# Moving four SiLU pieces of the convolution from the attention stage to the gate stage

## The chip, the cores and the metric

The kernel runs on the 8 NeuronCores of one Trainium2 chip. Each core computes one of the eight sequences of the batch, and no core waits for another. The metric is the device time of one execution in microseconds (us), which is that of the slowest core. Lower is better.

## The reference, cut to what matters

```python
h = rms_norm(x, g_norm_mix) * (1.0 + scale_m) + shift_m
q_a, kv_a, k_rope, conv_in, gate_logits = jnp.split(h @ w_in, IN_SPLITS, axis=-1)
...
y_a = mla_attention(q_nope, q_rope, k_nope, k_rope, v) @ w_attn_o   # 8 heads, 2048 x 2048 scores each
u, u_gate = jnp.split(conv_in, 2, axis=-1)
z = depthwise_conv(u * jax.nn.sigmoid(u_gate), w_dw, b_dw)          # 512 channels, width 31
z = jax.nn.silu(layer_norm(z, g_conv_ln, b_conv_ln))
y_b = z @ w_conv_out
merged = jax.nn.sigmoid(g_a) * y_a + jax.nn.sigmoid(g_b) * y_b
x = x + gate_m * (merged @ w_out)
...                                                                  # SwiGLU feed-forward, final RMSNorm
```

The change concerns the `silu` of `z`, 512 channels by 2048 positions. SiLU is computed as `y * (tanh(y) + 1)` with `y` half of the normalised value, so each piece needs one tanh on ScalarE (ACT) and one product on VectorE (DVE).

## The kernel before, in words

Activations lie channel by position, and the 2048 positions are four groups of 512 (`GT`, group index g). A projection is a `lin`: 8 or 4 matmuls of 128x512 that add up in one of the 8 banks of PSUM. The order of work is written out by `plan()`, and every engine walks the same list `T.order` and takes its own part of each label. Semaphores hold the engines together.

1. A front stage makes the normalised input, the convolution and its statistics. At its end the convolution's result `zc` lies in SBUF as 16 rows `k` of 128x512 f32, in a layout in which the partitions hold 32 channels by 4 phases of the position.
2. The attention stage is a list of 171 triples n. PE computes three score tiles `S(n)` (L1005) into three banks, ACT takes their exponentials in one 128x1536 instruction (L1210) into one of three `pT` buffers, and PE multiplies three tiles with the values, `PV(n)` (L1018). Two sets of three banks alternate, so `S(n+2)` waits for exponential n. Once per head (16 tiles) DVE takes a reciprocal (L1463) and a product (L1465), and PE has a query projection `qh` (L906). From the later part on, `mods` adds small matmuls (L878). Between the triples `plan()` puts the layer norm of the convolution, `zn` (DVE, three steps for each of 8 pieces j of two rows), and for the pieces j = 0 to 3 also `zt` (tanh, ACT, L1223) and `zy` (product, DVE, L1444). `zt` for these four writes into `tz[0]`, which is the buffer of two tiles `tt`.
3. The gate stage (`gates_apart`) begins after the last `PV`. For c = 0 to 7 it runs `ga`, `wao` for group 0 and `ga`, `wao` for group 1: a gate projection of 8 matmuls (L873), whose tanh is on ACT (L1144), and the attention output's of 4 matmuls, joined with the gate by DVE (L1472). Then it does the same for the other branch with `gb` and `wco`. `wco` reads the finished convolution branch `zs`. The pieces j = 4 to 7 of `zt` and `zy` stand in the first four rounds of this stage, with `tz[1]` in the space of the values, free once all `PV` are done. `LAST` gives these projections all eight banks in turn.
4. Then come the output projection `wo`, the feed-forward part and the same again for groups 2 and 3.

The product `zy` writes bf16 rows `zsP` in the phase layout. The SP queue moves them into the channel layout `zs` with 64 DMAs of 32 KB (L764): for each row k it waits for the product of its piece and issues four DMAs. Then it waits for all 64 (L766) and issues the residual input `x1`, eight DMAs of 512 KB (L771). PE waits for all 64 before its first `wco`:

```python
            for k in range(16):
                e.wait_ge(s["zsl"], k // 2 + 1)
                ...
                for f in range(4):
                    e.dma_start(out=zsg[...], in_=zsP[...]).then_inc(s["zsd"], 16)
            e.wait_ge(s["zsd"], 64 * 16)
...
                    if g == 0 and label[2] == 0:        # PE, label "wco"
                        e.wait_ge(s["zsd"], 64 * 16)
```

Weights of the gate stage and after are loaded by the POOL queue in order (L791).

Of the kernel before, what the change touches and what calls it, by code (L numbers as in the profile page):

```python
# [10 lines left out]
AF = mybir.ActivationFunctionType  # L11
# [4 lines left out]
NH = 8  # L16
DFF = 2816
NFF = DFF // 128
GT = 512
NG = S // GT  # L20
# [30 lines left out]
def tiles_of(n):  # L51

    return range(3 * n, min(3 * n + 3, NKT))
# [306 lines left out]
def plan():  # L360
    t = Table()
# [23 lines left out]
    def late(label, loads=()):  # L385

        t.order.append(label)
        placed(label, loads)
# [33 lines left out]
    def late_tile(label):  # L422
        n = t.ring("p", label, NTP)
        if n < NTP:
            freed = ("zsl", 4) if n < 2 else t.free(("pvh", NH * NG - 1)) if n == 2 else t.free(("qh", NG - 1, NH - 1))
            t.tile[("p", label)] = (n, freed)
        return n

# [4 lines left out]
    def gates_apart(a, b):  # L433

        for c in range(8):
            late(("ga", a, c), [("ga", 0, c), ("wa", 0, c)])
            late(("wao", a, c))
            if c < 4:
                t.order.append(("zt", 4 + c))
            late(("ga", b, c))  # L440
            late(("wao", b, c))
            if c < 4:
                t.order.append(("zy", 4 + c))
        for c in range(8):
            late(("gb", a, c), [("gb", 0, c), ("wc", 0, c)])
            late(("wco", a, c))
            late(("gb", b, c))
            late(("wco", b, c))
# [60 lines left out]
    def put(head, kt, label):  # L509
        at.setdefault((16 * head + kt) // 3, []).append((head, label))  # L510

    parts = [("zn", j, i) for j in range(8) for i in range(3)]
    for j in range(4):
        parts.insert(parts.index(("zn", j + 1, 0)) + 1, ("zy", j))
    for i, part in enumerate(parts):
        put(1 + i // 2, 4 if i % 2 == 0 else 13, part)
        if part[0] == "zn" and part[1] < 4 and part[2] == 2:
            put(1 + (i + 1) // 2, 14 if i % 2 == 0 else 5, ("zt", part[1]))
    for hd in range(2, NH):
        put(hd - 2, 11, ("qh", 0, hd))  # L520
    for g in range(1, NG):
# [46 lines left out]
def build_nc():  # L568
# [28 lines left out]
    def sb(name, shape, dtype):  # L597
        return nc.alloc_sbuf_tensor(name, list(shape), dtype)
# [17 lines left out]
    zc = U1f[:, 0:8192].rearrange("p (k n) -> p k n", k=16)  # L616
    zsP = U1[:, 0:16384].rearrange("p (k n) -> p k n", k=16)
# [25 lines left out]
    tta = sb("tt", [128, NT * GT], F32)  # L643
    tt = [tta[:, i * GT:(i + 1) * GT] for i in range(NT)]
    KVf = KV.bitcast(F32)
    part = [KVf[:, i * 4096:(i + 1) * 4096].rearrange("p (c n) -> p c n", c=8) for i in range(2)]
    tz = [tta[:, 0:2 * GT].rearrange("p (k n) -> p k n", k=2), KVf[:, 8192:9216].rearrange("p (k n) -> p k n", k=2)]
    rec = tt[2]
    tp = list(tt) + [wqt.bitcast(F32)[:, i * GT:(i + 1) * GT] for i in range(2)] + [qat.bitcast(F32)[:, :]]
    sqa = sb("sqa", [128, NSQ * GT], BF16)  # L650
# [22 lines left out]
    def bank(b, r0=0, r1=128, n=512):  # L673
        return PSB[r0:r1, b * 512:b * 512 + n]

    def hcol(g):

        return slice((g % 2) * GT, (g % 2 + 1) * GT)
# [14 lines left out]
    with contextlib.ExitStack() as stack:  # L693
        s = {n: stack.enter_context(nc.semaphore("s_" + n)) for n in names}
# [423 lines left out]
        def _(e):  # L1118
            def need(event):
                if event is not None:  # L1120
                    e.wait_ge(s[event[0]], event[1])
# [5 lines left out]
            def rstd(label, out, before, scale=1.0):  # L1127

                need(T.full(label))
                b = T.bank[label][0]  # L1130
                need(before)
                e.activation(out=out, in_=bank(b), func=AF.Ln, scale=scale, bias=epsc).then_inc(s["fr%d" % b], 1)
                need(T.free(label))
                if label == ("st2", NG - 1):
                    e.activation(out=bank(b), in_=out, func=AF.Exp, scale=-0.5).then_inc(s["rsp"], 1)
                    e.wait_ge(s["rsp"], 1)
                e.activation(out=out, in_=out, func=AF.Exp, scale=-0.5).then_inc(s["rs"], 1)
# [14 lines left out]
            for label in T.front:  # L1152
                kind = label[0]
                g = label[1] if len(label) > 1 else 0
                if kind == "xs":
                    c = label[2]
# [8 lines left out]
                elif kind == "h" and g == 1:  # L1165
                    c = label[2]
# [27 lines left out]
                elif kind == "cv":  # L1194
                    k = g
# [6 lines left out]
            for label in T.order:  # L1202
                kind, g = label[0], label[1]
                if kind == "S":
                    N = label[2]
                    w = 512 * len(tiles_of(N))
                    e.wait_ge(s["S"], N + 1)
                    if N >= NPT:
                        e.wait_ge(s["pv"], 3 * (N - NPT + 1))
                    e.activation(out=pT[N % NPT][:, 0:w], in_=PSB[:, 1536 * (N % 2):1536 * (N % 2) + w], func=AF.Exp,  # L1210
                                 scale=ATTN_SCALE).then_inc(s["exp"], 1)
                    if N == 1:
                        need(T.free(("cq",)))
                        e.activation(out=crs, in_=crs, func=AF.Ln).then_inc(s["cvr"], 1)
                        e.wait_ge(s["cvr"], 1)
                        e.activation(out=crs, in_=crs, func=AF.Exp, scale=-0.5).then_inc(s["cvr"], 1)
                elif kind == "zt":
                    e.wait_ge(s["zm"], 2 * g + 2)
                    if g:
                        e.wait_ge(s["zsl"], g)  # L1220
                    if g >= 4:
                        e.wait_ge(s["pv"], NKT)
                    e.activation(out=tz[g // 4], in_=zc[:, 2 * g:2 * g + 2, :], func=AF.Tanh).then_inc(s["zt"], 1)  # L1223
                elif kind in ("st1", "st2"):
                    rstd(label, rs[g % 2], NORM[label][1])
                elif kind == "nm":
                    c = label[2]
                    n = 32 + 8 * g + c
                    e.wait_ge(s["xh"], n + 17)
                    e.activation(out=m2T[:, c, hcol(g)], in_=xh[(n + 16) % NXH], func=AF.Identity, scale=gsT[:, 8 + c:9 + c],  # L1230
                                 bias=modT[:, 24 + c:25 + c]).then_inc(s["hw"], 1)
                elif kind in ("ga", "gb"):
                    if label == ("ga", 2, 0):
                        need(ADD[("d", 1, 6)])
                    tanh(label, "fr%d" % T.bank[label][0])
                elif kind == "g":
                    tanh(label, "tg")
                elif kind in ("wo", "d"):
                    need(T.free(label))
                    held = actT if kind == "wo" else m2T  # L1240
                    chunk = x1[:, label[2], hcol(g)]
                    e.activation(out=held[:, label[2], hcol(g)], in_=chunk, func=AF.Square).then_inc(s["sq"], 1)  # L1242
                    if kind == "d" and g == NG - 1 and label[2] in SIDE:
                        e.wait_ge(s["sq"], SQ[label][1])
                        e.activation(out=chunk, in_=chunk, func=AF.Identity, scale=vecs[:, V_GFIN + label[2]:V_GFIN + label[2] + 1]).then_inc(s["xg"], 1)
# [5 lines left out]
        def _(e):  # L1251
# [4 lines left out]
            def done(label):  # L1256
                return s["fr%d" % T.bank[label][0]]
# [48 lines left out]
            for half in range(2):  # L1306
                n = 9 * half
# [33 lines left out]
            for label in T.front:  # L1341
                kind = label[0]
                g = label[1] if len(label) > 1 else 0
                if kind == "xn":
                    c = label[2]
# [6 lines left out]
                elif kind == "h" and g != 1:  # L1352
                    c = label[2]
# [3 lines left out]
                elif kind == "glu":  # L1357
                    c = label[2]
# [6 lines left out]
                    i = T.tile[("t", ("ug", g, c))][0]  # L1365
# [19 lines left out]
                elif kind == "v":  # L1385
                    need(T.full(label))
                    if g == 0 and label[2] == 0:
                        e.wait_ge(s["zero"], 2)
                    e.tensor_copy(out=bass.AP(KV, VA + 768 * (4 * g + label[2]), [[KVW, 128], [192, 4], [128, 2], [1, 64]]),
                                  in_=bank(T.bank[label][0]).rearrange("p (a b d) -> p a b d", a=4, b=2)).then_inc(done(label), 1)  # L1390
                elif kind == "qn":
# [3 lines left out]
                    for i in range(2):  # L1395
                        qa = ("qa", g, i)
                        e.scalar_tensor_tensor(out=qans[g][:, i, :], in0=bank(T.bank[qa][0]), scalar=vecs[:, V_GQA + i:V_GQA + i + 1],
                                               in1=rs[0], op0=ALU.mult, op1=ALU.mult).then_inc(done(qa), 1)
                elif kind == "dg":
                    k = label[2]  # L1400
# [8 lines left out]
                elif kind == "cv":  # L1409
                    k = g  # L1410
# [14 lines left out]
            for label in T.order:  # L1425
                kind, g = label[0], label[1]
# [14 lines left out]
                                        scalar2=vecs[:, V_BLN + k:V_BLN + k + 1], op0=ALU.mult, op1=ALU.add).then_inc(s["zm"], 1)  # L1441
                elif kind == "zy":
                    e.wait_ge(s["zt"], g + 1)
                    e.scalar_tensor_tensor(out=zsP[:, 2 * g:2 * g + 2, 0:512], in0=tz[g // 4], scalar=1.0, in1=zc[:, 2 * g:2 * g + 2, :],  # L1444
                                           op0=ALU.add, op1=ALU.mult).then_inc(s["zsl"], 1)
                elif kind == "mods":
                    mods(g, 12 + 4 * g, 16 + 4 * g)
# [18 lines left out]
                elif kind in ("wao", "wco"):  # L1466
# [3 lines left out]
                    i = T.tile[("p", first)][0]  # L1470
# [8 lines left out]
                elif kind in ("wo", "d"):  # L1479
                    c = label[2]  # L1480
# [6 lines left out]
                elif kind == "nm":  # L1487
                    c = label[2]
                    n = 32 + 8 * g + c
# [4 lines left out]
                elif kind == "fx":  # L1494
                    c = label[2]
                    if c == 0 and g == NG - 1:
                        e.wait_ge(s["rsp"], 1)
                    elif c == 0:
                        need(NORM[("st2", g)][0])
                    e.scalar_tensor_tensor(out=x1[:, c, hcol(g)], in0=x1[:, c, hcol(g)], scalar=vecs[:, V_GFIN + c:V_GFIN + c + 1],  # L1500
                                           in1=rs[g % 2] if g < NG - 1 else bank(T.bank[("st2", g)][0]), op0=ALU.mult, op1=ALU.mult).then_inc(s["fx"], 1)
                elif kind == "g":
                    i = T.tile[("p", label)][0]
# [100 lines left out]
```

## Time and profile before

| | |
|---|---|
| time, median of 3 runs | 1157.25 us (1156.69 to 1158.59) |
| time of the profiled execution | 1157.64 us |
| span of its slowest core (core 4) | 1156.0 us |
| spans of the eight cores | 1148.3 to 1156.0 us |
| busy, PE / DVE / ACT / POOL | 1079.2 / 586.2 / 531.5 / 233.5 us |
| attention stage on core 4 | about 195 to 450.5 us |
| first gate half, `ga` and `wao` | about 450.5 to 492 us |
| second gate half, `gb` and `wco` | about 492 to 533.5 us |

The span runs from the first to the last instruction of a core, and the profiled execution's time is 1.6 us above the longest span. Times within the span are counted from its start. PE is the matmul engine TensorE, PEld its weight loads, which run beside the matmuls. Matmuls overlap in the records, so a matmul of 512 columns shows about 380 ns while one starts every 216 ns.

### The profile page before, as it was taken

Reading aid. Unit: us, or ns where it says so; the run is one execution under the profiler, and the core shown is the slowest. Engines: PE = TensorE matmul, PEld = TensorE weight load, DVE = VectorE, ACT = ScalarE, POOL = GpSimd, SP = SyncE. Lnnn points to the kernel's source line nnn. Section 1 sums busy time; section 2 is a strip of 40 time slices with the busy share of each in tenths; the row PEclk is TensorE's granted clock in tenths of the full one; section 3 lists DMA queues with packets and bytes.
Section 4 is the critical chain, followed back from the end, with each engine's and each line's share of the span. In section 5 each row is a group of like instructions: output and inputs, shape, how many; then the busy total and the mean of one; then the engine's idle time right before and its main releaser. Section 6 shows DMA issues by size and latency. Waiting matters only on the chain.

```text
span 1156.0 us, 16863 instructions; the slowest of 8 cores (1148.3 to 1156.0 us)
## 1 busy us (share of the span) xinstructions
PE 1079.2 (93%) x5181; PEld 483.1 (42%) x5284; DVE 586.2 (51%) x723; ACT 531.5 (46%) x628; POOL 233.5 (20%) x379
## 2 busy tenths in 40 slices
PE   1599998999999999999899999999999899999994
PEld 0244443333444444444344444444444344444442
DVE  6438853688965666354643433113644644343114
ACT  2458675999999996222811111113222811111112
POOL 1117400000011012123411111242113321111322
PEclk9999999999999999999999999999999999999998
DMA  9995120000033444994464555347993454554324
GB/s 174 170 201 130 30 53 10 6 14 19 10 47 65 73 73 67 162 215 69 74 92 73 75 79 72 53 79 121 215 201 56 73 92 76 80 78 68 52 49 146
DMA packets 69315, 100.96 MB, mean 87 GB/s; under 512 B 20976, under 2 KB 28656, under 8 KB 69232
## 3 DMA queue, kind: packets, MB, share of 16 engines
q0 software_dynamic: 41024, 68.99, 38.9%
q1 hardware_dynamic: 27776, 30.10, 10.1%
q8 instruction: 49, 0.80, 0.3%
q10 hardware_dynamic: 432, 0.79, 0.2%
q14 instruction: 34, 0.28, 0.1%
HBM read 153.21 MB, written 8.39 MB: 140 GB/s over the span
## 4 chain that ended last, share of the span: by engine, by line
PE 89%; DMA 4%; ACT 3%; DVE 2%; issue 2%; POOL 0%; POOLq 0%; ACTq 0%; DVEq 0%; SPq 0%
PE psb L1099 25%; PE psb L873 21%; PE psb L1112 13%; PE psb L1005 9%; PE psb L1018 9%; PE psb L941 4%; DMA KV<-w_ada_c 3%; PE psb L985 3%; PE psb L906 1%; PE psb L1046 1%; DMA U<-x_t 1%; PE psb L920 1%; PE psb L952 1%; DVE U L1500 1%; PE psb L878 1%
## 5 line engine op out<-in xcount | busy, mean ns | idle before, releaser
L1144 ACT ACTIVATE tt<-psb 128x512 f32<-128x512 f32 x93 | 55.2, 597 | 193.1 <-PE psb L1099 110.6
L1005 PE MATMUL psb<-U,KV 128*128 128x512 bf16 x499 | 136.9, 381 | 7.5 <-ACT U L1210 4.1
L1099 PE MATMUL psb<-U,KV 128*128 128x512 bf16 x628 | 140.1, 381 | 0.7
L1485 DVE SCALAR_TENSOR_TENSOR U<-psb,small,U 128x512 f32<-128x512 f32 x64 | 48.0, 751 | 148.5 <-PE psb L1112 120.3
L1463 DVE RECIPROCAL tt<-psb 64x512 f32<-64x512 f32 x32 | 107.4, 3355 | 30.8 <-PE psb L1018 30.4
L1099 PE MATMUL psb<-U,wr 128*128 128x512 bf16 x420 | 95.2, 383 | 3.6 <-DVE tt L1505 3.0
L1099 PEld LDWEIGHTS psb<-U,KV 128*128 128x128 bf16 x640 | 63.0, 98 | 77.1 <-issue 2.7
L1210 ACT ACTIVATE U<-psb 128x1536 bf16<-128x1536 f32 x57 | 83.2, 1460 | 7.0 <-PE psb L1005 6.2
L1210 ACT ACTIVATE xha<-psb 128x1536 bf16<-128x1536 f32 x57 | 83.3, 1461 | 4.6 <-PE psb L1005 4.0
L1210 ACT ACTIVATE sqa<-psb 128x1536 bf16<-128x1536 f32 (+1 forms) x57 | 82.9, 1454 | 3.6 <-PE psb L1005 2.9
L1144 ACT ACTIVATE wq<-psb 128x512 f32<-128x512 f32 x50 | 29.8, 598 | 115.6 <-PE psb L1099 76.3
L1242 ACT ACTIVATE U<-U 128x512 bf16<-128x512 f32 x32 | 20.1, 629 | 132.9 <-DVE U L1485 132.9
L1112 PE MATMUL psb<-KV 128*128 128x512 bf16 x347 | 77.0, 379 | 0.3
L1005 PEld LDWEIGHTS psb<-U,KV 128*128 128x128 bf16 x512 | 44.5, 97 | 75.5 <-issue 39.6
L791 POOL DMA_DIRECT2D wr<-w_ada_c x32 | 17.1, 550 | 263.8 <-PE psb L906 133.2
L1505 DVE SCALAR_TENSOR_TENSOR tt<-tt,psb 128x512 f32<-128x512 f32 x45 | 30.9, 687 | 76.3 <-ACT tt L1144 76.3
L1099 PEld LDWEIGHTS psb<-U,wr 128*128 128x128 bf16 x432 | 42.4, 98 | 54.9 <-issue 4.6
L873 PE MATMUL psb<-hT,KV 128*128 128x512 bf16 x249 | 59.8, 379 | 0.3
L873 PE MATMUL psb<-hT,wr 128*128 128x512 bf16 x250 | 59.5, 379 | 0.5 <-issue 0.2
L941 PE MATMUL psb<-hT,U 128*128 128x512 bf16 x253 | 57.6, 381 | 0.2
L1099 PE MATMUL psb<-U,cs 128*128 128x512 bf16 x237 | 54.2, 383 | 3.2 <-DVE tt L1505 3.0
L873 PE MATMUL psb<-U,KV 128*128 128x512 bf16 x223 | 54.2, 379 | 0.2
(199 smaller groups left out, 1605.8 us busy)
## 6 DMA issues: line engine op xcount, KB each, us to landing
KV<-w_gu_c POOLq DMA_DIRECT2D x44, 256.0 KB, 4.8
U<-x_t SPq DMA_DIRECT2D x32, 256.0 KB, 7.3
wr<-w_ada_c POOLq DMA_DIRECT2D x32, 256.0 KB, 6.3
U<-x_t SPq DMA_DIRECT2D x16, 512.0 KB, 18.1
out<-U SPq DMA_DIRECT2D x29, 256.0 KB, 3.5
wr<-w_gu_c POOLq DMA_DIRECT2D x28, 256.0 KB, 5.0
KV<-w_ada_c POOLq DMA_DIRECT2D x4, 1024.0 KB, 30.0
KV<-w_gate_c POOLq DMA_DIRECT2D x16, 256.0 KB, 6.7
```

What stands on the lines that cost most here:

```text
L873: i = e.matmul(bank(b), w[:, k, :], rhs[k], start=(k == 0), stop=(k == nk - 1))
L941: m = e.matmul(bank(b), win9[:, i, k, :], hT[:, k, gcol(g)], start=(k == 0), stop=(k == 7))
L985: m = e.matmul(bank(b), dg[k][:, d * 128:(d + 1) * 128], zP[:, k, d:d + 512], start=(d == 0), stop=(d == 8))
L1005: m = e.matmul(bank(3 * (n % 2) + j - 3 * n), kT[:, hd, kt * 128:(kt + 1) * 128], qT[:, hd, :], start=True, stop=True)
L1018: e.matmul(bank(6 + H % 2), v_and_ones(kt, H % NH), pT[n % NPT][:, i * 512:(i + 1) * 512], start=(kt == 0), stop=(kt == 15)).then_inc(s["p ...
L1099: m = e.matmul(bank(b), w[:, k, :], m2T[:, k, hcol(g)], start=(k == 0), stop=(k == 7))
L1112: m = e.matmul(bank(b), w[:, k % 8, :], actT[:, k, hcol(g)], start=(k == 0), stop=(k == NFF - 1))
L1144: e.activation(out=tiles[i], in_=bank(T.bank[label][0]), func=AF.Tanh, scale=0.5).then_inc(s[sem], 1)
L1210: e.activation(out=pT[N % NPT][:, 0:w], in_=PSB[:, 1536 * (N % 2):1536 * (N % 2) + w], func=AF.Exp, scale=ATTN_SCALE).then_inc(s["exp"], 1)
L1463: e.reciprocal(out=rec[o, :], in_=bank(b)[dn, :]).then_inc(s["rc"], 1)
L1485: e.scalar_tensor_tensor(out=x1[:, c, hcol(g)], in0=bank(T.bank[label][0]), scalar=ghT[:, col:col + 1], in1=x1[:, c, hcol(g)], op0=ALU.mul ...
L1505: e.scalar_tensor_tensor(out=tp[i], in0=tp[i], scalar=1.0, in1=bank(T.bank[label][0]), op0=ALU.add, op1=ALU.mult).then_inc(done(label), 1)
```

## The change

All eight pieces of `zt` and `zy` stand in the gate stage, two in each of the rounds c = 0 to 3: `zt`, `zy` of piece 2c after group 0's `wao`, and of piece 2c + 1 after group 1's `wao`. The attention stage keeps `zn` alone. There is one buffer `tz`, the one in the space of the values. The first two tiles of the gates' ring no longer wait for the fourth product.

```diff
     def late_tile(label):
-            freed = ("zsl", 4) if n < 2 else t.free(("pvh", NH * NG - 1)) if n == 2 else t.free(("qh", NG - 1, NH - 1))
+            freed = None if n < 2 else t.free(("pvh", NH * NG - 1)) if n == 2 else t.free(("qh", NG - 1, NH - 1))
...
             late(("ga", a, c), [("ga", 0, c), ("wa", 0, c)])
             late(("wao", a, c))
             if c < 4:
-                t.order.append(("zt", 4 + c))
+                t.order.append(("zt", 2 * c))
+                t.order.append(("zy", 2 * c))
             late(("ga", b, c))
             late(("wao", b, c))
             if c < 4:
-                t.order.append(("zy", 4 + c))
+                t.order.append(("zt", 2 * c + 1))
+                t.order.append(("zy", 2 * c + 1))
...
     parts = [("zn", j, i) for j in range(8) for i in range(3)]
-    for j in range(4):
-        parts.insert(parts.index(("zn", j + 1, 0)) + 1, ("zy", j))
     for i, part in enumerate(parts):
         put(1 + i // 2, 4 if i % 2 == 0 else 13, part)
-        if part[0] == "zn" and part[1] < 4 and part[2] == 2:
-            put(1 + (i + 1) // 2, 14 if i % 2 == 0 else 5, ("zt", part[1]))
...
-    tz = [tta[:, 0:2 * GT].rearrange(...), KVf[:, 8192:9216].rearrange(...)]
+    tz = KVf[:, 8192:9216].rearrange("p (k n) -> p k n", k=2)
...
                     if g:
                         e.wait_ge(s["zsl"], g)
-                    if g >= 4:
+                    if g == 0:
                         e.wait_ge(s["pv"], NKT)
-                    e.activation(out=tz[g // 4], in_=zc[:, 2 * g:2 * g + 2, :], func=AF.Tanh).then_inc(s["zt"], 1)
+                    e.activation(out=tz, in_=zc[:, 2 * g:2 * g + 2, :], func=AF.Tanh).then_inc(s["zt"], 1)
```

## Rows read from the trace of the kernel before

**Rows 1.** Page: busy in 40 slices, granted clock, and the ending chain by engine.

```profile
PE   1599998999999999999899999999999899999994
ACT  2458675999999996222811111113222811111112
PEclk9999999999999999999999999999999999999998
...
PE 89%; DMA 4%; ACT 3%; DVE 2%; issue 2%; POOL 0%; POOLq 0%; ACTq 0%; DVEq 0%; SPq 0%
```

**Rows 2.** Windows, core 4: PE, PEld, DVE, ACT, POOL busy; clock; DMA share, GB/s.

```profile
222.00:231.00 9.00, 6.78 (x25) 2.56 (x23) 5.21 (x4) 7.69 (x7) 0.00 (x0) 0.81 0.07 15
...
277.00:287.00 10.00, 9.95 (x46) 4.17 (x46) 8.19 (x8) 9.85 (x9) 0.00 (x0) 1.00 0.13 28
...
400.00:450.00 50.00, 49.36 (x304) 21.69 (x309) 30.79 (x24) 46.93 (x35) 6.38 (x12) 1.00 0.37 59
450.50:492.00 41.50, 41.34 (x190) 18.87 (x193) 18.91 (x21) 13.31 (x20) 11.65 (x22) 1.00 0.93 141
```

**Rows 3.** Timeline around the tanhs, core 4: start, us, instruction [idle before].

```profile
222.60 1.28 ACT L1223 ACT_TABLE_LOAD   x1
...
226.43 1.21 PE L1005 MATMUL psb<-U,KV 128*128 128x512 bf16 x3 [2.22 <-ACT U L1210]
...
244.47 0.81 PE L1005 MATMUL psb<-U,KV 128*128 128x512 bf16 x3 [0.68 <-ACT sqa L1210]
...
259.60 0.81 PE L1005 MATMUL psb<-U,KV 128*128 128x512 bf16 x3 [0.79 <-ACT U L1210]
...
275.84 0.81 PE L1005 MATMUL psb<-U,KV 128*128 128x512 bf16 x3 [0.79 <-ACT sqa L1210]
```

**Rows 4.** By line, tanh and product: ns min/median/max, first to last start.

```profile
L1223 ACT ACTIVATE tt<-U x4: 1047/1048/1056, 223.9 to 273.3; 128x1024 f32<-128x1024 f32 x4
L1444 DVE SCALAR_TENSOR_TENSOR U<-KV,U x4: 1218/1218/1219, 456.8 to 472.3; 128x1024 bf16<-128x1024 f32 x4
```

**Rows 5.** Core 1: its span, and the first window of group 2.

```profile
core 1: 1155.9 us, clock 0.992
...
222.00:231.00 9.00, 6.78 (x33) 2.77 (x31) 6.67 (x5) 8.83 (x8) 0.00 (x0) 1.00 0.03 7
```

**Rows 6.** SP queue, core 4: timeline; then time to landing of L764, L771.

```profile
227.15 5.13 SPq L764 DMA_DIRECT2D U<-U  x8
...
458.05 23.50 SPq L764 DMA_DIRECT2D U<-U  x32
...
476.43 0.58 SPq L764 DMA_DIRECT2D U<-U  x1
...
480.95 0.60 SPq L764 DMA_DIRECT2D U<-U  x1
...
482.95 9.53 SPq L771 DMA_DIRECT2D U<-x_t  x8
...
DMA to landing us min/median/max: 1.9/2.1/10.6
...
DMA to landing us min/median/max: 9.4/18.1/30.8
```

**Rows 7.** Timeline of the gate stage, core 4: first tanh, joins, first `wco`.

```profile
452.68 0.60 ACT L1144 ACTIVATE tt<-psb 128x512 f32<-128x512 f32 x1 [2.62 <-PE psb L873]
...
455.16 0.69 DVE L1472 SCALAR_TENSOR_TENSOR KV<-tt,psb 128x512 f32<-128x512 f32 x1
...
456.16 0.69 DVE L1472 SCALAR_TENSOR_TENSOR KV<-tt,psb 128x512 f32<-128x512 f32 x1 [0.31 <-PE psb L873]
456.76 1.22 DVE L1444 SCALAR_TENSOR_TENSOR U<-KV,U 128x1024 bf16<-128x1024 f32 x1
...
493.59 0.74 PEld L873 LDWEIGHTS psb<-U,KV 128*128 128x128 bf16 x4
```

**Rows 8.** Timeline of core 1: its shuffle DMAs and its first `wco`.

```profile
457.89 22.81 SPq L764 DMA_DIRECT2D U<-U  x32
...
493.43 0.53 PEld L873 LDWEIGHTS psb<-U,KV 128*128 128x128 bf16 x3
```

**Rows 9.** Timeline, core 4: the first user of `x1`, on DVE.

```profile
535.59 0.75 DVE L1485 SCALAR_TENSOR_TENSOR U<-psb,small,U 128x512 f32<-128x512 f32 x1 [0.25 <-remote]
```

More of the change, by code:

```diff
@@ L646, in build_nc @@
     part = [KVf[:, i * 4096:(i + 1) * 4096].rearrange("p (c n) -> p c n", c=8) for i in range(2)]
-    tz = [tta[:, 0:2 * GT].rearrange("p (k n) -> p k n", k=2), KVf[:, 8192:9216].rearrange("p (k n) -> p k n", k=2)]
+    tz = KVf[:, 8192:9216].rearrange("p (k n) -> p k n", k=2)
     rec = tt[2]
@@ L1443, in _ @@
                     e.wait_ge(s["zt"], g + 1)
-                    e.scalar_tensor_tensor(out=zsP[:, 2 * g:2 * g + 2, 0:512], in0=tz[g // 4], scalar=1.0, in1=zc[:, 2 * g:2 * g + 2, :],
+                    e.scalar_tensor_tensor(out=zsP[:, 2 * g:2 * g + 2, 0:512], in0=tz, scalar=1.0, in1=zc[:, 2 * g:2 * g + 2, :],
                                            op0=ALU.add, op1=ALU.mult).then_inc(s["zsl"], 1)
```

## The prediction, written before the changed kernel was run

> **What bounds the kernel now.** I read the page first. PE is at 9 tenths in nearly every slice, its clock is at the full level, and 89% of the chain that ended last is PE [rows 1]. So a microsecond counts if PE loses or regains it. ACT is at 9 only in the attention slices; in the gate slices it is at 2 or below [rows 1]. That is the picture on which the change rests: the four tanhs leave the one stage where ACT is full.
>
> Next I asked the windows and the timeline whether ACT really holds PE back there. In a stretch of attention without a tanh, PE is busy 9.95 of 10 us and ACT 9.85, in the late part 49.36 of 50 against 46.93 [rows 2]. PE and ACT are near level, and PE is slightly the fuller one. Around each tanh the picture turns: PE idles 2.22, 0.68, 0.79 and 0.79 us, each time until an exponential frees its banks [rows 3]. That is 4.48 us. As PE is full everywhere else up to 450 us, it doesn't make this up later; without the tanhs it is regained.
>
> The first wait also costs clock. In the 9 us around it the granted clock is 0.81 on core 4 [rows 2], which is the lower level, 1.2 GHz, for part of the stretch: 0.19 x 9 = 1.7 us. It came after an idle time of 2.22 us. On core 1 the same wait stands in the same window and the clock stays at 1.00 [rows 5], so the 1.7 us is there on some cores only. Core 1's span is 1155.9 us, 0.1 below core 4's.
>
> Last I read the SP queue and the gate stage, because each product of `zy` is followed by eight DMAs. There the rows show a second resource near its limit. The 32 DMAs of the gate stage were issued in 23.50 us without a pause worth naming, 0.73 us each, though the four products that they wait for end by 473.5 (last start 472.3 and 1.22 us) [rows 4, 6]. The queue ran 8 us behind the last product: it is bound by its own pace.
>
> **The change, part by part.**
>
> *Removed from attention: four tanhs of 1.05 us, the table load of 1.28 us [rows 3, 4], four products, 32 DMAs.* The gain is PE's idle time, 4.48 us, and 1.7 us of clock where it was lost: 6.2 us on core 4, 4.5 us on core 1 [rows 2, 3, 5]. Bounds: 4.5 and 6.2. The products leave DVE, on which PE doesn't wait here, so nothing for them.
>
> The table load goes to the first gate tanh. By the rows the switch cost PE about 1.5 us (2.22 against 0.68 to 0.79 at the tanhs without one) [rows 3]. The Trainium skill, "ScalarE: Activation LUTs", section "What ACT_TABLE_LOAD costs", counts 2.66 us for a switch, the load and a drain. The trace shows the 1.28 us load and no such drain; by the page's figure the part removed would be 1.2 us larger and the sum below that much smaller, an estimate that I don't use.
>
> *ACT and DVE in the gate stage.* A round of `ga` and `wao` takes PE 41.5 / 8 = 5.2 us [rows 2]. In rounds 0 to 3 ACT would do two gate tanhs of 0.60 and two of 1.05, 3.3 us, and DVE two joins of 0.69 and two products of 1.22, 3.8 us [rows 4, 7]. Both fit. There is one `tz` now, so tanh 2c+1 waits for product 2c, and the gate tanhs queue behind that wait on ACT: about 1.2 us for the product and 1.05 for the tanh, with 1.28 for the table load in round 0. PE notices only when a bank comes round again, after eight projections or two rounds, 10.4 us. I cost this at nothing; what hides it is that distance. If it were gone, each of the seven waits could cost a microsecond. The four joins queued behind the products on DVE have the same cover.
>
> *When the shuffle starts.* Product 0 comes behind the first `wao` join instead of behind the second, 455.16 instead of 456.16, so everything starts 1.00 us earlier: first DMA at 458.05 - 1.00 = 457.05 [rows 6, 7]. Its tanh is ready: gate tanh at 452.68 + 1.28 table + about 0.5 + 1.05 = 455.5, before 455.8. The products follow at two a round and the eighth ends near 473.7, about as now.
>
> *When it ends.* Now 64 DMAs stand in the gate stage, not 32. The products give eight DMAs each 2.6 us, the queue needs over 5, so its pace sets the end. That pace has two levels in the rows. The 25th starts at 476.43; the 24 before it took 18.38 us, 0.766 each; from there the last 8 took 0.646 each ((480.95 - 476.43) / 7), and eight issued in attention took 5.13 us, 0.64 each [rows 6]. The slow stretch is the one in which the gate stage's weights are fetched as well (DMA share 0.93 over the half, [rows 2]). I keep both: from 457.05 to 476.43 at 0.766 gives 25.3, the other 37.7 to the last start at 0.646 give 24.4 us, so the last starts at 500.8. From the last start to the release of the wait it is 482.95 - 480.95 = 2.0 us [rows 6]: 502.8. PE asks for it at 493.59 [rows 7]. PE now waits 9.2 us where it didn't wait at all. Bounds: all at 0.64 gives a last start at 497.4, release 499.4, a wait of 5.8; all at 0.766 gives 507.3 and 13.7.
>
> This wait is PE's own, in order: `gb` and `wco` of all rounds stand behind it, and ACT and DVE behind them. Nothing else is to do meanwhile.
>
> *The clock there.* After the 2.22 us idle time the clock fell on some cores [rows 2, 5]; a wait of 9 us is longer, so I count 1.7 us on every core. Bounds 0 and twice that, 3.4.
>
> *What else is behind SP.* The `x1` loads start when PE resumes, at 502.8 instead of 482.95. Before, they were needed 52.6 us after their start (535.59 - 482.95) [rows 6, 9]; now from `wco` on, about 42. Their issue takes 9.5 us and a landing 18.1, 28 together; even with the longest landing, 30.8, it is 40 [rows 6]. Hidden; if the cover were gone, `wo` would wait for the difference.
>
> The sum for core 4: 9.2 + 1.7 - 6.2 = +4.7, to 1160.7. For core 1: its 32 DMAs took 22.81 instead of 23.50, so 43.8 us from first to last start become 42.5; first start 457.89 - 1.00, release at 456.89 + 42.5 + 2.0 = 501.4, wanted at 493.43 [rows 8]: wait 8.0, and 8.0 + 1.7 - 4.5 = +5.2, to 1161.1. Core 1 becomes the slowest. With the 1.6 us around the span the profiled time would be 1162.7 against 1157.64; that execution was 0.4 us above the median of its runs, so the median becomes **1162.3 us**, 0.44% more.
>
> **The rivals.**
>
> *A, the shuffle is hidden and the kernel gets faster.* One mechanism: the queue's pace is not its own but that of the bytes, and the added DMAs, 32 x 32 KB = 1 MB, fit between. For it speaks that the pace differed with the load. Against it: eight DMAs in attention, with little beside them (28 GB/s in all), still took 0.64 us each [rows 2, 6]. It would end 8 us after the last product, at 482, and leave the gain, 6.2: 1151.4. It decides from the point where wait and clock loss reach the gain: 4.5 + 1.7 = 6.2, release at 498.1, a pace of 0.62 us. Chance 0.08. "DMA: Bandwidth & Descriptors" in the Trainium skill, section "Issuing engines are not separate DMA queues", says the sequencer time of starting a DMA is usually small beside the transfer. By that rule A is what happens; the rows of the quiet stretch don't bear it out for 32 KB pieces.
>
> *B, about no change.* The fast pace all along and a clock that holds: 5.8 - 6.2 = -0.4, or with the clock loss +1.3: 1156.9 to 1158.6. For it: less `x1` traffic beside the shuffle. Against: the 24 at 0.766. Chance 0.10.
>
> *C, the loaded pace all along.* 13.7 + 1.7 - 4.5 to 6.2 = +9.2 to +10.9: 1166.5 to 1168. For it: the DMA share stays near 0.9 in the second half too. Against: the tail at 0.646. Chance 0.13.
>
> *D, the gain doesn't come*, because PE's idle times in attention turn up elsewhere, say at the query projections or DVE's reciprocals. Then 9.2 + 1.7 = +10.9: 1168. Against: ACT idles where no tanh is. Chance 0.04.
>
> *E, the single `tz` holds up PE's banks* on top of the forecast, seven times a microsecond less what the later wait absorbs; as PE stands still afterwards anyway, most is absorbed: near 1163 too. Chance 0.02.
>
> **How the numbers follow.** The forecast, a wait between 6.5 and 13 us, has 0.63: net +2 to +9. With B, C, D and E that leaves 8 in 100 for A, below the range. The range of 8 in 10 takes the forecast, most of C and the upper part of B: 1158.3 to 1167.5. A measurement of this kernel tells about 0.2%, 2.3 us, from no change. Slower by more than that: nearly all of the forecast, C, D and E, 0.80. Within it: B and the forecast's low edge, 0.11. Faster: A, with a little of B, 0.09.
>
> **What would show it.** In the profile after, ACT shows no L1223 before the last exponential, and PE's four idle times at the exponentials are gone; the gate stage begins about 6 us earlier on cores that lost clock, 4.5 on the others. The table load stands ahead of the first gate tanh. SP shows 64 DMAs in one run of some 44 us. PE shows one wait of 8 to 9 us released by a DMA on its first `wco`, with a clock below 1.00 behind it, and from there to the end the stages are as long as before. I would be wrong if that wait is short, which means that the pace of issue wasn't what the rows of two quiet and one loaded stretch say, or if a second wait stands at `wo` for `x1`.

## The result, and the profile after

The changed kernel is slower. The ratio to the kernel before is 1.0101 (95% interval 1.0081 to 1.0122) in the first measurement, whose times are 1167.39 and 1170.32 us. Its other two runs, 1240.06 and 1349.74 us, had one die at a much lower clock and are left out, so the plain median of the four, 1205.19, says nothing. Repeated with more rounds, the ratio is 1.0081 (1.0065 to 1.0097): 1165.8 to 1169.1 us in five runs, against 1156.1 to 1159.6 of the kernel before beside them. So the change costs 9 to 12 us. The forecast was 5.05 us, to 1162.3, with a range that ends at 1167.5.

The profiled execution took 1167.39 us, its slowest core 1165.7. The spans show how uneven the cores are.

Cores of the changed kernel: span and mean granted clock.

```profile
core 1: 1159.2 us, clock 0.989
core 2: 1165.7 us, clock 0.988
...
core 4: 1162.4 us, clock 0.988
...
core 6: 1162.3 us, clock 0.987
```

Core 4, which the forecast followed, went from 1156.0 to 1162.4, and core 1 from 1155.9 to 1159.2; their forecasts were 1160.7 and 1161.1. The new slowest is core 2, which stood at 1151.8 before. Readings are on core 4 unless another is named.

What TensorE waited for between 196 and 510 us: us in total, times, longest.

```profile
PE psb L871 <- DMA U<-U: 10.7, 1, 10.7
PE psb L1016 <- DVE U L1337: 1.5, 4, 0.6
PE psb L1003 <- ACT sqa L1208: 1.1, 1, 1.1
PE psb L1003 <- ACT U L1208: 1.0, 1, 1.0
```

The four idle times at the tanhs [rows 3] are gone from attention; the two of 1.1 and 1.0 at the exponentials (L1003) are those of the stage's start, which stood in before too. In their place are the wait for the shuffle, as forecast, and a wait that was not in the sum: four times, 1.5 us together, PE's `PV` (L1016) waits for DVE's query rotation (L1337). Before, it was 0.2 us.

The same wait in the kernel before, core 4, 200 to 600 us.

```profile
PE psb L1018 <- DVE U L1339: 0.2, 1, 0.2
```

The exponentials of the changed kernel, by buffer: ns min/median/max, first and last start.

```profile
L1208 ACT ACTIVATE U<-psb x57: 1441/1458/1512, 195.0 to 440.8; 128x1536 bf16<-128x1536 f32 x57
...
L1208 ACT ACTIVATE sqa<-psb x57: 1112/1458/1498, 199.0 to 443.4; 128x1536 bf16<-128x1536 f32 x56, 128x1024 bf16<-128x1024 f32 x1
```

The same lines of the kernel before, core 4.

```profile
L1210 ACT ACTIVATE U<-psb x57: 1432/1451/1512, 196.0 to 446.3; 128x1536 bf16<-128x1536 f32 x57
...
L1210 ACT ACTIVATE sqa<-psb x57: 1112/1458/1498, 199.9 to 449.0; 128x1536 bf16<-128x1536 f32 x56, 128x1024 bf16<-128x1024 f32 x1
```

First to last exponential is 443.4 - 195.0 = 248.4 us, and on the other cores it is the same to 0.1 us. Before it was 253.0 on core 4 (196.0 to 449.0) and 251.3 on core 1 (197.5 to 448.8). So attention gained 4.6 and 2.9 us, where 6.2 and 4.5 were forecast. Both fall 1.6 short, and most of that is the new wait.

The gate stage: ACT, DVE and SP at its start, and PE at its first `wco`.

```profile
447.07 1.28 ACT L1142 ACT_TABLE_LOAD   x1 [2.54 <-PE psb L871]
448.37 0.60 ACT L1142 ACTIVATE tt<-psb 128x512 f32<-128x512 f32 x1
...
450.23 1.22 DVE L1442 SCALAR_TENSOR_TENSOR U<-KV,U 128x1024 bf16<-128x1024 f32 x1
...
451.54 1.06 ACT L1221 ACTIVATE KV<-U 128x1024 f32<-128x1024 f32 x1 [1.14 <-DVE U L1442]
...
451.52 45.87 SPq L762 DMA_DIRECT2D U<-U  x64
498.75 6.96 SPq L769 DMA_DIRECT2D U<-x_t  x8
...
499.14 1.87 PE L871 MATMUL psb<-U,KV 128*128 128x512 bf16 x4 [10.71 <-DMA U<-U]
```

This answers to [rows 6, 7]. The table load stands ahead of the first gate tanh, the first product starts at once behind the first join, and the second tanh waits 1.14 us for the product, all as worked out; none of it reaches PE. SP issues 64 DMAs in one run of 45.87 us, with `x1` right behind, and PE resumes when the last has landed.

Busy us of PE, PEld, DVE, ACT and POOL, granted clock, DMA share and GB/s in an attention stretch and behind the wait.

```profile
277.00:287.00 10.00, 9.45 (x44) 3.92 (x43) 9.59 (x8) 9.30 (x8) 0.00 (x0) 1.00 0.01 2
...
499.00:507.00 8.00, 7.86 (x28) 3.23 (x29) 2.75 (x4) 0.99 (x2) 1.06 (x2) 0.74 0.83 186
```

Behind the wait the clock is 0.74 over 8 us: 0.26 x 8 = 2.1 us lost. In the attention stretch of 10 us DVE is at 9.59, above PE and ACT. Over longer stretches it is not the fullest: between 220 and 300 us it is busy 17.8 to 18.0 of every 20 us, as it was before from 240 us on (17.3 to 17.8).

### The profile page after: what moved, and what is told of

Its sections match the earlier page's. It is cut to its first block, busy times and chain, and to the rows that moved or that the text cites. A ratio compares the mean times of both kernels' runs of the same rounds, so it can differ in the third digit from the quotient of the medians.

```text
span 1165.7 us, 16961 instructions; the slowest of 8 cores (1157.9 to 1165.7 us)
## 1 busy us (share of the span) xinstructions
PE 1086.3 (93%) x5284; PEld 482.8 (41%) x5284; DVE 586.0 (50%) x723; ACT 531.7 (46%) x628; POOL 234.3 (20%) x379
## 4 chain that ended last, share of the span: by engine, by line
PE 79%; DMA 7%; SPq 4%; DVE 4%; issue 3%; ACT 2%; POOL 1%; POOLq 0%; DVEq 0%; ACTq 0%
PE psb L1097 24%; PE psb L871 17%; PE psb L1110 12%; PE psb L1003 9%; PE psb L1016 8%; SPq L762 4%; DMA KV<-w_ada_c 3%; PE psb L983 3%; PE psb L939 2%; DMA U<-x_t 2%; DMA U<-w_in_c 2%; PE psb L904 1%; DVE tt L1461 1%; ACT U L1228 1%; PE psb L876 1%
## 5 line engine op out<-in xcount | busy, mean ns | idle before, releaser
L1003 PE MATMUL psb<-U,KV 128*128 128x512 bf16 x512 | 138.0, 378 | 2.4 <-ACT sqa L1208 1.1
L1003 PEld LDWEIGHTS psb<-U,KV 128*128 128x128 bf16 x512 | 44.3, 97 | 70.1 <-issue 33.8
L871 PE MATMUL psb<-U,KV 128*128 128x512 bf16 x224 | 55.0, 383 | 10.7 <-DMA U<-U 10.7
```

Source lines behind the costliest of these rows:

```text
L871: i = e.matmul(bank(b), w[:, k, :], rhs[k], start=(k == 0), stop=(k == nk - 1))
L1003: m = e.matmul(bank(3 * (n % 2) + j - 3 * n), kT[:, hd, kt * 128:(kt + 1) * 128], qT[:, hd, :], start=True, stop=True)
```

## Experiments

Four theories were to be told apart: that the time is lost to a queue's pace of issue (I), to packets or bytes, to the single buffer `tz`, or to something in the front stage; and for the attention stage, whether the new DVE wait comes from an order of two instructions (II) or from a full engine.

### The changed kernel again

No edit.

> The changed kernel unaltered, run again beside the kernel before, to size the change and its spread between cores. Theory I (queue pace): each core shows one TensorE wait of 7.5 to 11 us at its first wco, attention 4.6 us shorter on cores that lost clock at the first tanh and 2.9 on the others, and the time is 7 to 12 us above before, 1.006 to 1.010. Rival (the profiled execution was off by its front stage, 1.5 to 2 us late on the slowest core): the ratio comes out nearer the forecast, 1.004 to 1.006.

The ratio is 1.0081 (1.0065 to 1.0097). The wait at the first `wco` is 7.5 to 10.0 us on the eight cores, mean 8.4, and attention takes 248.4 us, to 0.1, on all of them. The queue needed 42.7 to 45.2 us. Core 0 was the slowest of this execution.

```profile
PE psb L871 <- DMA U<-U: 10.0, 1, 10.0
...
452.96 45.17 SPq L762 DMA_DIRECT2D U<-U  x64
```

Theory I's numbers hold, its ratio included. The rival, that the first profiled execution was off, falls.

### The same DMAs from two queues

```diff
-                for f in range(4):
+                for f in range(4 if k < 8 else 1):          # SP: 40 of the 64
...
+                    if kind == "ga" and g == 1 and label[2] >= 4:   # ACT, behind its gate tanh
+                        ...
+                        for k in (2 * label[2], 2 * label[2] + 1):
+                            c, q = k // 4, k % 4
+                            for f in range(1, 4):
+                                e.dma_start(out=zsg[...], in_=zsP[...]).then_inc(s["zsd"], 16)
```

> The changed kernel, with 24 of the 64 shuffle DMAs issued by the ACT queue in rounds 4 to 7 and 40 left to SP; same DMAs, same bytes, same packets. Theory I (the pace is the issue of one queue): SP needs 40 x 0.70 = 28 us, both queues end before TensorE asks, the wait at wco falls from 7.5 to 11 us to below 1, and the time falls below before, to about 1153 (ratio 0.996 to 0.998). Rival (the pace is set by the bytes or packets on the DMA engines that all queues share): the 64 DMAs still take 42 to 45 us together, the wait stays, ratio 1.006 to 1.010.

The ratio is 1.0039 (1.0026 to 1.0052), and a wait of 3.8 to 4.8 us on the eight cores: neither theory's number.

Core 4: SP's and ACT's issues, and the gate tanh between ACT's.

```profile
453.82 29.36 SPq L762 DMA_DIRECT2D U<-U  x40
...
472.88 4.02 ACTq L1241 DMA_DIRECT2D U<-U  x6
477.95 4.25 ACTq L1241 DMA_DIRECT2D U<-U  x6
...
482.36 0.60 ACT L1142 ACTIVATE tt<-psb 128x512 f32<-128x512 f32 x1 [3.83 <-issue]
...
488.31 3.86 ACTq L1241 DMA_DIRECT2D U<-U  x6
...
494.81 1.47 PE L871 MATMUL psb<-U,KV 128*128 128x512 bf16 x4 [4.08 <-DMA U<-U]
```

SP was done at 483.2 with 40 DMAs at 0.73 us each, and while it was at work ACT issued 12 of its own at 0.67 and 0.71. So the two queues issued side by side at nearly their full pace, and the engines behind them had room: bytes and packets do not set it. They do slow each other a little. SP's last eight, beside ACT's second six, took 0.76 us each where the same eight of the changed kernel took 0.69, and ACT's took 0.65 and 0.64 once SP was done. The wait that is left is of the experiment's own making. I had put ACT's last six DMAs into the round that ends where PE asks; they run to 492.2, and PE resumes at 494.8. They also hold up the gate tanhs, by 3.83 us here. The pace is per queue, but this split is no cure.

### Rows of 1 KB in place of four of 256 B

```diff
-    zsg = U3[:, 0:8192].rearrange("p (c g f n) -> p c g f n", c=4, g=4, f=4)
+    zsg = U3[:, 0:8192].rearrange("p (c f g n) -> p c f g n", c=4, g=4, f=4)
...
-                    lin(label, w, [zs[:, i, gcol(g)] for i in range(4)])
+                    lin(label, w, [zsg[:, i, :, g, :] for i in range(4)])
...
-                    e.dma_start(out=zsg[32 * q:32 * q + 32, c, :, f, :],
-                                in_=zsP[32 * f:32 * f + 32, k, 0:512].rearrange("p (g n) -> p g n", g=4))...
+                    e.dma_start(out=zs[32 * q:32 * q + 32, c, 512 * f:512 * f + 512],
+                                in_=zsP[32 * f:32 * f + 32, k, 0:512])...
```

> The changed kernel with the same 64 DMAs of 32 KB, but zs laid out so that each partition's row is one piece of 1 KB and not four of 256 B; TensorE reads its moving operand in four strided pieces. A quarter of the packets, the same number of issues. Theory I (cost per issue): 64 DMAs still take 41 to 45 us and the wait at wco stays 7 to 11 us. Rival (cost per packet or descriptor): the pace falls towards 0.3 us or below and the wait is gone.

The ratio is 1.0045 (1.0031 to 1.0059). Core 4: PE's wait, then the queue.

```profile
PE psb L871 <- DMA U<-U: 6.6, 1, 6.6
...
455.08 41.85 SPq L762 DMA_DIRECT2D U<-U  x64
```

A quarter of the packets, and still 0.65 us an issue: 40.9 to 42.1 us on the eight cores, against 42.7 to 45.2. The cost is per issue. With fewer packets the queue needs 1 to 4 us less: its first 24 issues take 15.1 to 16.6 us, against 16.3 to 18.8, and its last eight 0.61 to 0.63 us each, against 0.64 to 0.65. The wait, 5.7 to 6.8 us, is therefore shorter than the 7 to 11 that I expected.

### Half as many DMAs

```diff
-            for k in range(16):
-                e.wait_ge(s["zsl"], k // 2 + 1)
-                ...
+            for half in range(2):
+                ...
+                for q in range(4):
+                    k = 8 * half + q
+                    e.wait_ge(s["zsl"], (k + 4) // 2 + 1)
+                    for f in range(4):
+                        e.dma_start(out=zs[32 * q:32 * q + 32, 2 * half:2 * half + 2, 512 * f:512 * f + 512],
+                                    in_=zsP[32 * f:32 * f + 32, k:k + 5:4, 0:512]).then_inc(s["zsd"], 16)
-            e.wait_ge(s["zsd"], 64 * 16)
+            e.wait_ge(s["zsd"], 32 * 16)
```

> The layout of the run with rows of 1 KB, and each DMA takes two rows k of the same partitions: 32 DMAs of 64 KB, same bytes. Theory I: 32 issues of 0.65 to 0.77 us, 16 after the fourth product and 16 after the eighth, end about 16 us after the fourth or 11 us after the last product, before TensorE asks; no wait at wco, ratio 0.996 to 0.998. Rival (bytes): each issue takes twice as long, the wait stays at 7 us or more.

The ratio is 0.9968 (0.9955 to 0.9980): 3.7 us faster than before and 13 below the changed kernel. Between 300 and 560 us, PE waits for nothing at all.

```profile
458.27 21.12 SPq L763 DMA_DIRECT2D U<-U  x32
483.47 5.15 SPq L770 DMA_DIRECT2D U<-x_t  x8
...
L1209 ACT ACTIVATE sqa<-psb x57: 1112/1458/1498, 200.7 to 445.2; 128x1536 bf16<-128x1536 f32 x56, 128x1024 bf16<-128x1024 f32 x1
```

Each issue carries twice the bytes and takes 0.66 us. The tanhs, the products, the single `tz` and the table load are all in the gate stage as in the changed kernel, so none of these costs what the change lost; the number of issues does. Attention takes 248.4 us, as in the changed kernel, and from the last exponential to the first residual add it is 86.7 us, as before the change.

### And the layer-norm parts one tile later

```diff
-        put(1 + i // 2, 4 if i % 2 == 0 else 13, part)
+        put(1 + i // 2, 4 if i % 2 == 0 else 14, part)
```

> The kernel with 32 coarse DMAs, and in the attention stage the layer-norm parts that stood at tile 13 of a head stand at tile 14. In heads 1, 4, 7 and 10 tiles 11 and 13 fall into one triple, and there DVE did a part of 1.2 us before the query rotation on which TensorE's next PV waits. Theory II (this order makes the four waits of 1.5 us in all): they vanish, attention is 1.5 us shorter, 246.9 us from first to last exponential, and the time falls another 1.5 us below the coarse kernel, ratio 0.995 to 0.996. Rival (DVE is simply full once the pauses at the tanhs are gone): the waits only change their place, and attention stays at 248.4 us.

The ratio is 0.9951 (0.9936 to 0.9965), 1151.3 to 1153.1 us: the fastest version of this study, 5.7 us below before.

```profile
PE psb L1098 <- DVE tt L1504: 3.0, 1, 3.0
PE psb L1004 <- ACT sqa L1209: 1.1, 1, 1.1
...
L1209 ACT ACTIVATE sqa<-psb x57: 1105/1457/1495, 199.7 to 442.6; 128x1536 bf16<-128x1536 f32 x56, 128x1024 bf16<-128x1024 f32 x1
```

In attention no wait for DVE is left (the 3.0 us one stands later, near 570 us, and is in every kernel here), and the stage, from 195.8 to 442.6, is 246.8 us, against 248.4 in the run before this one. The waits came from the order of two instructions: with tiles 11 and 13 in one triple, DVE did 1.2 us of layer norm ahead of the rotation. The rival, a DVE that is simply full, falls.

### Controls on the kernel before

The DMAs and layout of "half as many", with four tanhs in attention:

> The kernel before, tanhs in attention, with the 32 coarse DMAs. Theory I: before never waited for the shuffle, so nothing changes, ratio 0.999 to 1.001, and the gain of the coarse kernel is all from the moved tanhs. Rival (the layout or the freed queue is a gain of its own, as residual loads start earlier): ratio near 0.997.

The ratio is 1.0004 (0.9994 to 1.0013). The new layout and the freed queue are worth nothing that shows by themselves, nor do they cost anything that shows.

The layer-norm parts at tile 14, with nothing else changed:

> The kernel before with the layer-norm parts at tile 14. Theory II says the pauses at the tanhs had hidden the DVE waits, of which before shows 0.2 us: nothing to win, ratio 0.999 to 1.001. Rival (order of DVE matters in both): 1 us or more faster, and the idle times at the tanhs unchanged.

The ratio is 0.9994 (0.9984 to 1.0004). PE's waits for ACT are the same to 0.1 us and the 0.2 us wait for DVE is gone; attention is 0.2 to 0.3 us shorter. The other 1.3 us that a fix of the DVE order gains are there only once the tanhs are away.

### Six pieces in the gate stage

```diff
-            if c < 4:
-                t.order.append(("zt", 4 + c))
+            if c < 3:
+                t.order.append(("zt", 2 + 2 * c))
+                t.order.append(("zy", 2 + 2 * c))
...             # and 3 + 2 * c behind group 1's wao; pieces 0 and 1 stay in attention
```

> The kernel before with only pieces 2 and 3 moved: six pieces and 48 DMAs of 32 KB in the gate stage, two tanhs and the table load left in attention. Theory I in numbers: the first DMA starts 6.6 us after the gate stage begins, 48 of them take 33 to 36 us, the last lands 41.5 to 44.5 us after that begin and TensorE asks 43.1 us after it: wait 0 to 1.5 us, so the wait appears between 48 and 64 DMAs. Two idle times of 0.79 us in attention go, less up to 1 us of new waits for DVE. Ratio 0.998 to 1.000. Rival (the wait grows in proportion to what is moved, half of the full change): wait 4 to 5 us, ratio 1.004.

The ratio is 1.0011 (0.9998 to 1.0024), so its time is not told from no change and not the small gain that I expected. Its waits are.

Core 4: PE's waits from 200 to 600 us, then the queue.

```profile
PE psb L1101 <- DVE tt L1507: 3.0, 1, 3.0
PE psb L1007 <- ACT U L1212: 2.2, 1, 2.2
PE psb L1007 <- ACT sqa L1212: 1.8, 2, 1.1
PE psb L1020 <- DVE U L1341: 0.6, 2, 0.3
458.31 33.98 SPq L766 DMA_DIRECT2D U<-U  x48
```

On none of the eight cores does PE wait for a shuffle DMA, with three quarters of them in the stage. The wait isn't proportional to what is moved; it starts between 48 and 64. Two of the pauses at the tanhs are gone (2 x 0.79), and the waits for DVE are 0.6 us in place of 0.2. The stage takes 450.2 - 197.9 = 252.3 us where it took 253.0, a gain of 0.7 that the spread of the measurement covers.

## Why the prediction was wrong, point by point

The wait for the shuffle came as forecast, but the sum around it was too small. The step that failed on every core is the gain in attention: it put the products on DVE at nothing, and 1.6 us of the gain did not come. Two terms were too small besides. The clock behind the wait cost 2.2 and 2.4 us on the mean of the eight cores of the two profiled executions, where 1.7 was counted, and the slowest core of each waited 10.7 and 10.0 us, where 9.2 was counted.

**What bounds the kernel: right.** Time was lost and regained on PE alone.

**The gain in attention: one term was missing.** The step reads "The products leave DVE, on which PE doesn't wait here, so nothing for them", and rival D, which held that the idle times turn up elsewhere, was judged against by ACT alone. The four idle times vanished, but 1.5 us are waits for DVE, of which before showed 0.2. That one, 0.23 us at head 1, stands ahead of the place of the first tanh and is in both kernels; those at heads 4, 7 and 10 (0.40, 0.30 and 0.55) are new. The 6.2 became 4.6 and the 4.5 became 2.9, below the bound of 4.5. The three new waits are 1.3 of the 1.6 us; where the other 0.3 went is not shown. The run at tile 14 takes 1.6 us off the stage, the old 0.2 among them. DVE did not become emptier, either: `plan()` places two parts a head, so without the four products the layer-norm steps move up into their places. That each pause had let DVE catch up is argued and not shown by a run of its own. It fits the run with six pieces, which keeps the pauses of 2.22 and 0.68 us: it has no wait at heads 4 and 7, and one of 0.33 us at head 10. The clock part was right: cores that had lost clock gained 1.7 us more.

**The table load and ACT's and DVE's share in the gate stage: right.** All hidden, the waits of ACT for the product among them (1.14 us and less). Rival E has no support.

**The start of the shuffle: right.** 6.6 us behind the stage's beginning, as worked out.

**The pace: right in kind and near on the mean, too fast for the slowest cores.** The forecast was 43.8 us from first to last start, 44.4 with the last issue, against 45.9 on core 4; the wait 9.2 against 10.7. On core 1 the forecast wait was 8.0 and the trace shows 7.7.

The 25th of the 64 issues, core 4.

```profile
470.94 0.59 SPq L762 DMA_DIRECT2D U<-U  x1
```

So the first 24 took 470.94 - 451.52 = 19.4 us, where the 18.4 of before were taken over. The other 39 took 25.8, where 0.646 each makes 25.2. The scatter is in the first part: over the eight cores of the two executions the first 24 take 16.3 to 19.5 us and the rest 25.4 to 26.1. What makes the first part slower on one core than on another is not shown. In the repeat core 4 itself waited 7.5 and core 0 10.0, so the wait is a scatter of 7.5 to 10.7, with means of 9.0 and 8.4 that are near the forecast. The kernel's time is that of the slowest core, and both times that core had a wait from the upper end.

**The clock behind the wait: too low on most cores.** I counted 1.7 us, one stretch like the one behind the 2.22 us pause. Core 4 lost 2.1. From the last exponential to the first residual add [rows 9] it took 535.6 - 449.0 = 86.6 us before and 542.9 - 443.4 = 99.5 after: 12.9 more, of which 10.7 are the wait. On core 6 it is 13.6 (542.8 - 442.6 = 100.2, less 86.6) with the same wait, 2.9 us for the clock; on core 5 it is 9.0 with a wait of 7.5, 1.5 us. The bound of 3.4 held.

**The sum.** Core 4: -4.6 + 10.7 + 2.2 = +8.3, where the forecast had +4.7. It shows as +6.4 in the span because this execution reached attention 1.0 us earlier and ended 0.9 shorter behind the residual add. For core 2 the parts are -2.9, +12.7, a front stage 1.5 longer, and 2.6 behind the residual add: 13.9 from 1151.8. One piece of those 2.6 is a second loss of clock, at PE's 3.0 us wait near 580 us; before, core 2 kept its clock there.

Core 2, the same wait in before and after: the clock is the third figure from the right.

```profile
566.00:582.00 16.00, 12.91 (x60) 5.74 (x60) 11.69 (x18) 9.69 (x14) 1.06 (x2) 1.00 0.14 23
```

```profile
576.00:592.00 16.00, 12.97 (x53) 5.45 (x52) 10.41 (x16) 10.19 (x15) 0.00 (x0) 0.89 0.19 35
```

That is 0.11 x 16 = 1.8 us. Why it falls on some cores and executions and not on others stays open: all eight cores show it after, five before, and no run here sets it by itself.

On the mean of the eight cores, in the first profiled executions of before and after, attention is 3.8 us shorter, the stretch from the last exponential to the first residual add 11.2 longer (9.0 of wait, 2.2 of clock), and the rest 0.7 longer: +8.1. In the repeat the mean of the eight spans is 8.3 us above before and the slowest span 9.1. The forecast had 4.7 for core 4 and 5.2 for core 1. So some 3 us of the miss stand on every core. What is left is the distance from the mean to the slowest core: it grew by 0.8 us in the repeat and by 2.4 in the first measurement, which has two executions.

**What else is behind SP: right.** PE has no other wait for a DMA up to 560 us on any core, so `x1` is hidden.

**The rivals.** A, hidden by bytes, is refuted by the run with fewer packets and by the coarse one. (Its 28 GB/s are those of a stretch 50 us later; around the eight DMAs that it speaks of it was 15 [rows 2, 6].) The rule of the Trainium skill that stood beside A ("DMA: Bandwidth & Descriptors", section "Issuing engines are not separate DMA queues") says that starting DMAs on several engines saves only sequencer time, and that this is usually small. The two-queue run agrees with the first half: sequencer time is what it saved. The second half did not hold for these 32 KB pieces: 0.65 us of issue against 2.1 us to landing [rows 6], and with 64 in a row the issue is what PE waited for. B, the fast pace all along and a clock that holds, didn't come: the shortest wait was 7.5 us, and every core lost clock. C, a loaded pace throughout, had its time near the measured one, 1166.5 to 1168, but not its mechanism; the last eight issues ran at the quiet pace, 0.65 us each. D, the gain doesn't come, was right in kind for 1.3 us of it, with DVE's query rotation as the place.

**The range.** It ended at 1167.5, and the two measured ratios, times 1157.25, are 1166.6 and 1168.9: 0.9 inside and 1.4 beyond. On core 4 each of three terms, 1.6, 1.5 and 0.5 us, was off to the same side, and on top came the slowest of eight cores, which was another one.

## What to carry to other kernels

Count the DMAs that a moved instruction releases and multiply by the queue's pace of issue; a queue that already runs back to back turns each of them into time, and fewer, larger DMAs cured it here, where this split over a second queue and another layout did not. When pauses of the bounding engine are removed, ask which other engine used them to catch up: its waits, nearly absent from the old trace, take part of the gain. With eight cores work out the mean core first, since that is where most of this miss stood, and then add the distance to the slowest.

## What the runs showed of the hardware that was not expected

- A DMA between two places in SBUF costs the SP queue nearly the same to issue whether it carries 32 KB in 128 pieces (0.64 to 0.65 us, last eight issues of each core), 32 KB in 32 rows of 1 KB (0.61 to 0.63), or 64 KB in 64 such rows (0.64 to 0.65). SP and ACT issue side by side, SP at 0.76 us and ACT at 0.67 to 0.71.
- TensorE's moving operand in four strided pieces of 128 columns costs nothing that shows: with it, and the coarse DMAs, in the kernel before, the ratio is 1.0004.
- After an idle time of 7.5 to 10.7 us the clock stayed at its lower level of 1.2 GHz long enough to cost 1.5 to 2.9 us; after one of 2.2 or 3.0 us it cost 1.7 us or nothing, from core to core.
